# RMS norms of a decoder trunk: a dummy square root ahead of each norm's root, and the last square added by a second accumulating matmul

**Profile.** The page is one execution under the profiler, slowest core; times in us unless marked ns, Lnnn a source line. Parts: engine busy times, 40 slices in busy tenths (PEclk is TensorE's granted clock), DMA queues, the critical chain, the costliest instruction groups (busy, mean ns, idle before and its releaser), DMA issues.

```text
span 2325.6 us, 29968 instructions
## 1 busy us (share of the span) xinstructions
PE 2143.8 (92%) x10980; PEld 1755.2 (75%) x10981; DVE 795.0 (34%) x1532; ACT 714.0 (31%) x1137; POOL 549.0 (24%) x257
## 2 busy tenths in 40 slices
PE   5999899997999999869998999978999999999857
PEld 3765467876888887657664678758999999999845
DVE  7453631255220324573536312551101111111044
ACT  4433443334542332443334433331000000000034
POOL 1322123442444444223221234411000000000011
PEclk8999999998999999989999999978999999999978
DMA  4311113332332332222211133226899989999721
GB/s 106 82 46 53 37 46 82 91 90 73 93 107 84 95 111 78 64 51 80 55 43 37 46 82 97 83 91 171 234 262 248 248 238 246 263 235 245 192 83 63
DMA packets 513134, 275.02 MB, mean 118 GB/s; under 512 B 22294, under 2 KB 505110, under 8 KB 513058
## 3 DMA queue, kind: packets, MB, share of 16 engines
q1 hardware_dynamic: 508770, 259.30, 41.3%
q0 software_dynamic: 4288, 14.71, 2.0%
HBM read 264.51 MB, written 9.44 MB: 118 GB/s over the span
## 4 chain that ended last, share of the span: by engine, by line
PE 81%; DVE 7%; issue 5%; ACT 4%; DMA 1%; POOL 1%; DVEq 0%; ACTq 0%; POOLq 0%; SPq 0%
PE ps L1183 25%; PE ps L822 15%; PE ps L823 15%; PE ps L824 15%; PE ps L897 3%; PE ps L872 3%; PE ps L884 2%; DVE rstd L1878 1%; POOL w_lo L720 1%; DVE tmp L2348 1%; ACT w_hi L1407 1%; DVE tmp L1894 1%; DMA x_tok<-in_x_dram 0%; DVE rstd L1874 0%; PE ps L961 0%
## 5 line engine op out<-in xcount | busy, mean ns | idle before, releaser
L720 POOL TENSOR_TENSOR w_lo<-w_raw,w_hi 128x1024 fp32r<-128x1024 f32 (+3 forms) x211 | 515.3, 2443 | 1141.8 <-ACT w_hi L1407 1141.8
L822 PE MATMUL ps<-h_hi,w_hi 128*128 128x512 f32 x1240 | 516.0, 416 | 68.2 <-DVE h_lo L1888 36.0
L823 PE MATMUL ps<-h_lo,w_hi 128*128 128x512 f32 x1240 | 491.4, 396 | 0.0
L824 PE MATMUL ps<-h_hi,w_lo 128*128 128x512 f32 x1240 | 491.3, 396 | 0.0
L1407 ACT ACTIVATE w_hi<-w_raw 128x1024 fp32r<-128x1024 f32 (+1 forms) x211 | 242.4, 1150 | 585.9 <-PE ps L824 585.7
L822 PEld LDWEIGHTS ps<-h_hi,w_hi 128*128 128x128 f32 x1240 | 239.4, 193 | 136.3 <-issue 66.7
L1183 PE MATMUL ps<-hg,ring_a 128*128 128x160 f32 x2048 | 287.1, 301 | 0.9 <-DVE hg L2272 0.9
L1183 PEld LDWEIGHTS ps<-hg,ring_a 128*128 128x128 f32 x2048 | 282.5, 191 | 1.1 <-issue 1.0
L824 PEld LDWEIGHTS ps<-h_hi,w_lo 128*128 128x128 f32 x1240 | 237.7, 192 | 51.8
L823 PEld LDWEIGHTS ps<-h_lo,w_hi 128*128 128x128 f32 x1240 | 238.8, 193 | 49.5 <-issue 5.7
L2254 DVE TENSOR_TENSOR ga<-silu,ps 128x160 f32<-128x160 f32 x88 | 28.3, 321 | 356.8 <-PE ps L1183 356.8
(11 more groups left out here) (268 smaller groups left out, 2629.4 us busy)
## 6 DMA issues: line engine op xcount, KB each, us to landing
w_raw<-in_w_in_dram SPq DMA_DIRECT2D x92, 512.0 KB, 3.7
ring_a<-in_w_exp_gate_dram SPq DMA_DIRECT2D x64, 512.0 KB, 4.9
ring_a<-in_w_exp_up_dram SPq DMA_DIRECT2D x64, 512.0 KB, 4.8
ring_b<-in_w_exp_down_dram SPq DMA_DIRECT2D x32, 704.0 KB, 6.3
ring_a<-in_w_exp_down_dram SPq DMA_DIRECT2D x32, 704.0 KB, 7.9
ring_b<-in_w_exp_gate_dram SPq DMA_DIRECT2D x24, 512.0 KB, 5.8
ring_b<-in_w_exp_up_dram SPq DMA_DIRECT2D x24, 512.0 KB, 5.6
w_raw<-in_w_ffn_gate_dram SPq DMA_DIRECT2D x22, 512.0 KB, 3.8
```

The source lines that it names most:

```text
L720: nc.gpsimd.tensor_tensor(w_lo[:, s, 0:n * width], w_raw[:, s, 0:n * width], w_hi[:, s, 0:n * width].bitcast(F32), ALU.subtract).then_inc( ...
L822: nc.tensor.matmul(dst, wh, hi[:, k, :], start=(first and i == 0), stop=False)
L823: nc.tensor.matmul(dst, wh, lo[:, k, :], start=False, stop=False)
L824: matmul = nc.tensor.matmul(dst, wl, hi[:, k, :], start=False, stop=(last and i == n - 1))
```

**Old kernel.**

- median of 3 runs: 2332.05 us (2329.6 to 2334.99)
- profiled execution, its own time: 2327.59 us
- its span in the trace: 2325.6 us
- TensorE matmul busy: 2143.8 us (92%)
- VectorE busy: 795.0 us (34%)
- ScalarE busy: 714.0 us (31%)
- GpSimd busy: 549.0 us (24%)
- mean granted clock of TensorE: 0.96

**Task.**

```python
def rmsnorm(x, gain):
    xf = x.astype(jnp.float32)
    y = xf * lax.rsqrt(jnp.mean(xf * xf, axis=-1, keepdims=True) + NORM_EPS)
    return (y * gain.astype(jnp.float32)).astype(x.dtype)

for i in range(DEPTH):                       # DEPTH = 2
    h = rmsnorm(x, mix_norm[i])
    ...                                      # three attentions, gated
    x = x + merged @ w_out[i]
    h = rmsnorm(x, ffn_norm[i])
    x = x + swiglu(h, ...)                   # layer 0
    x = x + top-2-of-8 experts(h)            # layer 1
    g = jax.nn.sigmoid(rmsnorm(x, ple_norm[i]) @ w_ple_gate[i])
    x = x + g * (p[i] @ w_ple_proj[i])
return rmsnorm(x, final_norm)
```

**Change tried.** prepare_root() takes the square root of one column into an unused element; it stands ahead of the last stage that squares x (at the start, before the loop of w_out, before the last down projection, ahead of the last experts' outputs, and in the embedding stage behind its last sigmoid). The eighth square is no longer added to rstd by VectorE: norm_total multiplies the sum of seven as soon as it is ready, and then the eighth square itself, into the same accumulator. For this the last iteration of three loops on VectorE is written out behind its loop. The counts of the semaphores follow.

```diff
--- before.py
+++ after.py
@@ -845,9 +845,11 @@
 
             def norm_total():
 
-                pe.wait_ge(sum_ready, t.sum_ready.next(KC))
-                nc.tensor.matmul(ps[:, 7, :], ones, rstd[:], start=True, stop=True).then_inc(norm_mm, t.norm_mm.inc())
-                t.sq_ready.add(KC), t.root_ready.add()
+                pe.wait_ge(sum_ready, t.sum_ready.next(KC - 1))
+                nc.tensor.matmul(ps[:, 7, :], ones, rstd[:], start=True, stop=False)
+                pe.wait_ge(sq_ready, t.sq_ready.next(KC))
+                nc.tensor.matmul(ps[:, 7, :], ones, sq[:, 1, :], start=False, stop=True).then_inc(norm_mm, t.norm_mm.inc())
+                t.root_ready.add()
 
             def norm_sums(chunks, bank=7):
 
@@ -1412,6 +1414,9 @@
                 act.wait_ge(sum_ready, t.sum_ready.now(back=1))
                 A(sq[:, s, :], x[:, k, :], ACT.Square).then_inc(sq_ready, t.sq_ready.inc())
                 t.sum_ready.add()
+
+            def prepare_root():
+                A(gate[:, 12:13], ones[:, 0:1], ACT.Sqrt)
 
             def root(bank, dim):
                 act.wait_ge(norm_mm, t.norm_mm.now())
@@ -1563,9 +1568,11 @@
                 keep(KEPT_EARLY + u, FILL_BANKS[u % 2])
 
             act.wait_ge(table_landed, 32)
+            prepare_root()
             for k in range(KC):
                 act.wait_ge(x_turned, t.x_turned.next())
                 square(k, k % 2)
+            t.sum_ready.add(-1)
             split_hi(2)
             split_hi()
 
@@ -1795,20 +1806,23 @@
                 else:
                     norm_hi(range(KC), h_hi)
 
-                def gates(split, block):
+                def gates(split, block, last=False):
                     for s in range(2):
                         if split:
                             split_hi(split[s])
                         act.wait_ge(unit_done, t.unit_done.next())
                         act.wait_ge(x_upd, t.x_upd.now(back=1))
                         A(sg[:, s, :], ps[:, 2 + s, :], ACT.Sigmoid).then_inc(sig_ready, t.sig_ready.inc())
+                        if last and s:
+                            prepare_root()
                         act.wait_ge(x_upd, t.x_upd.next())
                         square(block + s, s)
 
                 with turns(act, KC // 2 - 1, {t.hi_done: 2, t.w_landed0: 16, t.w_landed1: 16, t.unit_done: 2, t.x_upd: 2, t.sig_ready: 2,
                                               t.sum_ready: 2, t.sq_ready: 2}) as m:
                     gates((1, 1), m * 2)
-                gates(None if last_layer else (2, 1), KC - 2)
+                gates(None if last_layer else (2, 1), KC - 2, last=True)
+                t.sum_ready.add(-1)
                 act.wait_ge(x_upd, t.x_upd.now())
             t.norm_mm.add()
             root(7, D)
@@ -2130,8 +2144,8 @@
                 V.tensor_copy(x[:, k, :], ps[:, k % 2, :]).then_inc(x_turned, t.x_turned.inc())
                 if k >= 2:
                     add_square(k % 2)
-            for s in range(2):
-                add_square(s)
+            add_square(0)
+            t.sq_ready.add()
             dve.wait_ge(setup_landed, SETUP_LANDED)
             dve.wait_ge(x_turned, t.x_turned.now())
 
@@ -2198,11 +2212,18 @@
                 for n in range(KEPT):
                     merge(KC - KEPT + n, 1, [kept[3 * n + b][:] for b in range(3)], n % 2 * 3)
                 clear_sum()
-                with turns(dve, KC // 2, {t.unit_done: 2, t.x_upd: 2, t.sq_ready: 2, t.sum_ready: 2}) as m:
+                def merged_out(m, last=False):
                     for s in range(2):
                         dve.wait_ge(unit_done, t.unit_done.next())
                         V.tensor_tensor(x[:, m * 2 + s, :], x[:, m * 2 + s, :], ps[:, 6 + s, :], ALU.add).then_inc(x_upd, t.x_upd.inc())
-                        add_square(s)
+                        if last and s:
+                            t.sq_ready.add()
+                        else:
+                            add_square(s)
+
+                with turns(dve, KC // 2 - 1, {t.unit_done: 2, t.x_upd: 2, t.sq_ready: 2, t.sum_ready: 2}) as m:
+                    merged_out(m)
+                merged_out(KC // 2 - 1, last=True)
                 dve.wait_ge(x_upd, t.x_upd.now())
                 norm(x, KC, gains[:, 3 * l + 1, :], h_hi, h_lo, full=h_full if l % 2 else None)
                 for c in range(PLE // P):
@@ -2219,12 +2240,18 @@
                         V.tensor_tensor(a_lo[:, f, :], tmp[:, 0, :], a_hi[:, f, :].bitcast(F32), ALU.subtract).then_inc(alo_ready, t.alo_ready.inc())
                     if half:
                         clear_sum()
-                    with turns(dve, KC // 2, {t.unit_done: 2, t.x_upd: 2} | ({t.sq_ready: 2, t.sum_ready: 2} if half else {})) as m:
+                    def expert_out(m, last=False):
                         for s in range(2):
                             dve.wait_ge(unit_done, t.unit_done.next())
                             V.tensor_tensor(x[:, m * 2 + s, :], x[:, m * 2 + s, :], ps[:, 2 + s, :], ALU.add).then_inc(x_upd, t.x_upd.inc())
-                            if half:
+                            if half and last and s:
+                                t.sq_ready.add()
+                            elif half:
                                 add_square(s)
+
+                    with turns(dve, KC // 2 - 1, {t.unit_done: 2, t.x_upd: 2} | ({t.sq_ready: 2, t.sum_ready: 2} if half else {})) as m:
+                        expert_out(m)
+                    expert_out(KC // 2 - 1, last=True)
                     dve.wait_ge(x_upd, t.x_upd.now())
 
                 def select(e):
@@ -2341,14 +2368,21 @@
                 norm(x, KC, gains[:, 3 * l + 2, :], h_hi, h_lo)
                 dve.wait_ge(pp_ready, t.pp_ready.next(KC))
                 clear_sum()
-                with turns(dve, KC // 2, {t.unit_done: 2, t.sig_ready: 2, t.dve_step: 2, t.x_upd: 2, t.sq_ready: 2, t.sum_ready: 2}) as m:
+                def embedding_out(m, last=False):
                     for s in range(2):
                         t.unit_done.add()
                         dve.wait_ge(sig_ready, t.sig_ready.next())
                         V.tensor_tensor(tmp[:, s, :], sg[:, s, :], pp[:, m * 2 + s, :], ALU.mult).then_inc(dve_step, t.dve_step.inc())
                         dve.wait_ge(dve_step, t.dve_step.now())
                         V.tensor_tensor(x[:, m * 2 + s, :], x[:, m * 2 + s, :], tmp[:, s, :], ALU.add).then_inc(x_upd, t.x_upd.inc())
-                        add_square(s)
+                        if last and s:
+                            t.sq_ready.add()
+                        else:
+                            add_square(s)
+
+                with turns(dve, KC // 2 - 1, {t.unit_done: 2, t.sig_ready: 2, t.dve_step: 2, t.x_upd: 2, t.sq_ready: 2, t.sum_ready: 2}) as m:
+                    embedding_out(m)
+                embedding_out(KC // 2 - 1, last=True)
                 dve.wait_ge(x_upd, t.x_upd.now())
 
             dve.wait_ge(root_ready, t.root_ready.next())
```

**Outcome.** The edit saved 0.8% of the run time.

The changed kernel took 2313.01 us (median of 4, 2309.1 to 2313.63) where the kernel before took 2333.52 us in the same comparison (median of 4): ratio 0.992, 95% interval 0.9902 to 0.9937, so 15 to 23 us faster. Forecast were 2321 us and 2315 to 2329. In a second comparison with more runs the medians stood at 2314.79 us (4 runs) and 2330.18 us (13 runs): ratio 0.993 (0.9909 to 0.9952), 15.4 us. The spans of the first two traces, 2325.6 and 2311.8 us, differ by 13.8 us. One execution of the kernel before took 3183.64 us at a mean granted clock of 0.645; no ratio here counts it.

The account below looks back on a forecast made before the run. TensorE (92% busy) was taken to bound the kernel, standing idle at norms. Terms 7.8 + 3.2, with the start nil, gave 11 us, so 2321 us, range 2315 to 2329; faster 0.76, the same 0.18, slower 0.06.

Parts of the forecast that it names:

- the 2.6 us that were taken for each of these norms: Norms behind product loops (546, 926, 1533 us): 2.6 us gained at each, 7.8 in all, between a 3.3 and a 1.8 case.
- the dummy root brings nothing at the three norms behind product loops: At 926 us and alike at 546 and 1533: the table load at 927.26 is already hidden, so no gain.
- 3.3 us with the high clock: Norm at 926 us: after so short a gap the high clock is expected, second matmul ends near 928.6, 3.3 us go.
- 1.8 with the low one: Norm at 926 us: were both matmuls slow, TensorE would end near 930.1 and 1.8 us go.
- a matmul after a gap of 1.26 us had taken 0.49 us: At 2290.33 us: first matmul after 1.26 us of idleness took 0.49 us, cited for expecting the high clock.
- The two norms behind a sigmoid stage: Load on the path (2307.62 to 2308.92): 1.3 us at each; accumulation little, 1.5 us more at high clock; together 3.2.
- The start was called nil: Start of the kernel: first square loses its 1.28 us load, the pair of slow matmuls costs about 0.9 us: nil.
- peeled iterations and the load in front of weight loops cost nothing: VectorE's peeled iterations should cost nothing; one dummy load joins ScalarE before some weight loops, where it waits several us per unit.
- The forecast gain of 11 us: Whole kernel: 7.8 at norms behind product loops plus 3.2 at those behind sigmoid stages, 11 us, so 2321 us.

**Why the change gave more than was forecast.**

**The main cause of the gain** is the second accumulating matmul at the three norms that follow a product loop. It takes VectorE's last addition, and the wait for it, off the path, and the total now starts after 0.78 us of idleness of TensorE, at the high clock, where it started after 4.2 to 4.5 us, at the low one. Each of these norms became 3.45 us shorter (47.24 to 43.78, 63.67 to 60.22, 47.23 to 43.78 us), 10.4 us in all. The addition had taken 2.3 us at each of them, beside a split of GpSimd's of the same length. With the accumulation alone, without any dummy root, the kernel was 12.3 us faster (ratio 0.9946, 0.993 to 0.9963); with the dummy roots alone 3.0 us (ratio 0.9987, 0.9976 to 0.9998).

**How much of it is the clock.** With the addition left in place and three spare matmuls ahead of the total, the total's pair of passes took 1.13 us instead of 2.04 and each of these norms was 1.0 us shorter; 2.45 of the 3.45 us are what the accumulation adds to that. The clock counts twice in the changed kernel, since it has two matmuls there: at the start of the program, where both ran slow, they took 3.75 us from start to end, and at the feed-forward norm of layer 0, where both ran fast, 2.01. Had they been slow at these norms too, an estimate from those two lengths is 3.45 - 1.74 = 1.7 us for each, half of what was gained. No run has the accumulation at the low clock at these norms, so this split stays an estimate.

```profile
24.72 2.04 PE L849 MATMUL ps<-rstd,const 128*128 128x512 f32 x2 [3.23 <-DVE rstd L1888]
26.56 1.91 PE L851 MATMUL ps<-sq,const 128*128 128x512 f32 x2
...
546.38 1.12 PE L849 MATMUL ps<-rstd,const 128*128 128x512 f32 x2 [0.78 <-DVE x L2218]
...
547.34 1.05 PE L851 MATMUL ps<-sq,const 128*128 128x512 f32 x2
```

The Trainium skill says in "TensorE: Matmul & The Clock Gate", Part 1: The HAM clock gate, that the throttled state is the default and that activity releases it. The traces agree: with three matmuls ahead of it that compute nothing, the total's pair took 1.13 us instead of 2.04, and the kernel was 6.3 us faster (ratio 0.9973, 0.996 to 0.9985).

**Step by step.** The mechanism was forecast rightly at the norms behind product loops; what failed is the size of terms of the sum, first of all the 2.6 us that were taken for each of these norms.

1. That the dummy root brings nothing at the three norms behind product loops, since the load is already hidden there: right. With the dummy roots alone they kept their lengths to 0.01 us.
2. That these norms gain 3.3 us with the high clock and 1.8 with the low one: right at the high end (3.45 measured), and the low end agrees with the estimate of 1.7. The step that failed is the next: the sum took 2.6, a mean of the two cases, for each. The trace had pointed to the high clock, since a matmul after a gap of 1.26 us had taken 0.49 us; the gaps here were 0.78 us and the pairs took 1.13. The term was 10.4 us and not 7.8.
3. What the clock does behind the norm was left out of the sum. The embedding products of layer 0 follow the total directly. They began at 1.2 GHz before (0.63 us each) and at 2.4 GHz after (0.39 us), and the stage from the reciprocal to the next clearing fell from 21.84 to 20.37 us: 1.5 us more.
4. The two norms behind a sigmoid stage were given 3.2 us together. The load was worth 1.3 us at each as said. From x final to the reciprocal the mixer norm of layer 1 fell from 5.83 to 4.43 us (both matmuls slow, so the accumulation gave only 0.1), the final norm from 5.84 to 2.93 us (both fast, 1.6 from the accumulation): 4.3 us. The whole embedding stage of layer 0, which ends in that mixer norm, shows less, 58.66 us before and 58.08 and 59.49 in two traces of the changed kernel, as its first products vary by about 1 us.
5. The start was called nil, since the first square loses its load. It cost 0.8 us: the reciprocal came at 29.32 us instead of 28.48. The first squares did start 1.06 us earlier, but VectorE's additions did not follow (17.10 us against 17.05); the dummy roots alone brought this reciprocal forward by 0.17 us. So the price of two slow matmuls where one had stood was not paid back. First the kernel before, then the changed one:

```profile
16.38 1.15 ACT L1413 ACTIVATE sq<-x 128x512 f32<-128x512 f32 x2
17.05 0.69 DVE L1874 TENSOR_TENSOR rstd<-rstd,sq 128x512 f32<-128x512 f32 x1
```

```profile
15.32 1.41 ACT L1415 ACTIVATE sq<-x 128x512 f32<-128x512 f32 x2 [7.01 <-DVE x L2144]
...
17.10 0.68 DVE L1888 TENSOR_TENSOR rstd<-rstd,sq 128x512 f32<-128x512 f32 x1
```

6. That peeled iterations and the load in front of weight loops cost nothing: right in the feed-forward network, whose stages took 319.40 us before and 319.19 after, and not quite in the two sigmoid stages. From the first to the last update of x these took 41.53 and 39.24 us before and 41.75 and 39.52 after, 0.5 us more together. Their third pair of blocks took 12.5 us in all four traces with the additions as they were, and 12.7 us in layer 0 and 12.8 in layer 1 in all three with the accumulation. In the loop TensorE idled 1.23 us for an update of x before (at 991.00 us) and 1.30 after (at 986.33); why is not shown.

The terms give 10.4 + 1.5 + 4.3 - 0.8 - 0.5 = 14.9 us, against 13.8 us between the two spans, in which stages that the change does not touch scatter by some us, and 15.4 us between the medians of 4 and 13 runs. The forecast gain of 11 us was short by some 4. That is half of the distance from 2321 to 2313 us. The other half is mostly scatter of the runs: the forecast started from 2332.05 us, a median of three, where 13 later runs of the kernel before had 2330.18 us (1.9 us), and four later runs of the changed kernel had 2314.79 us and not 2313.01 (1.8 us). So the first comparison's 20.5 us is too large a figure for the change.

**The table load.** The Trainium skill gives in "ScalarE: Activation LUTs", What ACT_TABLE_LOAD costs, about 1283 ns for the load and about 1380 ns for a drain with it. The first agrees with the loads in these traces (1.28 us). The second is not seen here: with the load taken off the path of the final norm, from x final to the reciprocal it took 4.55 us instead of 5.84, 1.29 us less.

**What to carry to other kernels.**

Where a chain of additions ends in a matmul that sums over partitions, let the matmul's accumulator take the last term: it removes an addition and a hand-over from the path, and the early matmul also shortens TensorE's idle gap. Cost every matmul behind a gap, and the dense work behind that, at the clock that rows with the same gap and the same work ahead of it show, as one case and not as a mean of two; by the estimate above the clock was worth as much here as the removed work. Look also at the engine that truly holds up a stage: the load at the start was on ScalarE's path and not on the kernel's. Before a table load is moved, see whether it stands before or after the wait in the trace: of the six here only two stood on the path.

**What the hardware showed that was not expected.**

- A gap's length alone did not tell the clock. After dense products and 2.14 us of idleness a pair of passes took 1.13 us (the final norm); after a single matmul, itself behind 0.9 us of idleness, and 2.09 us more, it took 2.08 us at a granted clock of 0.50.
- The same program lost different amounts inside its attentions: the two mixers together took 950.2 us in one trace of the changed kernel and 955.9 us in the other, and TensorE was busy there for 897.0 and 901.5 us with the same matmuls. One trace of the kernel before shows 950.0 us. The 13 runs of the kernel before in the last comparison ran from 2325.1 us, at a mean granted clock of 0.963, to 2333.87 us, at 0.956. A forecast of 11 us on medians of three or four such runs inherits several microseconds of that.
